# One decoder layer on eight cores: tile 2's norm applied behind w_in, and six steps put elsewhere in the program order

### What is the reference?

```python
def layer(x, pool_hist, conv_hist, start_pos, mk, mv, ...):      # D_MODEL 1024, 2048 tokens a prompt
    h = rmsnorm(x, g_mix)
    u = h @ w_in                                   # 1024 -> 1536
    a, val, gate = u[..., :512], u[..., 512:1024], u[..., 1024:]
    glu = val * jax.nn.sigmoid(gate)
    a_ext = jnp.concatenate([pool_hist, a], axis=1)      # 15 old rows (sample tokens; zeros for prompts)
    g_ext = jnp.concatenate([conv_hist, glu], axis=1)    # 30 old rows
    ya = pool_mixer(a_ext, start_pos, ...)         # trailing means over 2/4/8/16 rows, minus the row, 128x128 maps
    yb = conv_mixer(g_ext, ...)                    # depthwise conv of 31 taps, LayerNorm, SiLU
    x = x + jnp.concatenate([ya, yb], axis=-1) @ w_out
    x = x + cross_attn(rmsnorm(x, g_attn), mk, mv, w_q, w_o)   # 4 heads of 256, 256 memory tokens
    h = rmsnorm(x, g_ffn)
    x = x + (jax.nn.silu(h @ w_gate) * (h @ w_up)) @ w_down    # 1024 -> 2816 -> 1024
    return x, a_ext[:, -15:], g_ext[:, -30:]
# mk, mv = rmsnorm(mem, g_mem) @ w_k, @ w_v ; the result is rmsnorm(x, g_final)
```

### What was edited?

Six kinds of steps are moved. The old rows of the sample tokens (`samph`, `samp`) are loaded ahead of tile 4's x and worked off in two halves, one before w_out of tile 2, one in w_in of tile 4. The load of the folding weights (`load_ring(8..11)`, w_qt) stands behind GpSimd's second pooling group of tile 4 in place of the fourth. Squares and first sums of the norms (`sq`, `tree`) of mixer tiles 2 and 4 and of attention block 2 are at other steps. The output step (2, 7) of attention stands behind the transposes. The pieces of w_o for the sample tokens cost 2.0 units in place of 1.2, which spaces them wider in the feed-forward part. The last of w_out's steps of tile 3 are split 5 and 3 around the last convolution. With `RAW = 3`, tile 2 is multiplied by the gain alone ahead of w_in, and the norm's factor is applied by VectorE as w_in's results leave PSUM (8 products for `g` and `v`, 4 for `a`, which ScalarE copied before).

```diff
-RAW = 2
+RAW = 3
@@ first_steps
+            if (t, c) == (0, 3):
+                yield "sq", "n1", 2, 0
...
-    yield "sq", "n1", 2, 0
     yield "sq", "n1", 2, 1
     for t in range(2):
         for c in range(4):
             yield "a", t, c
-            if (t, c) == (0, 3):
+            if (t, c) == (1, 0):
                 yield "tree", "n1", 2
-            if (t, c) == (1, 1):
-                yield "sum", "n1", 2
-                yield "rs", "n1", 2
-    yield "load", "mem"
     for k in range(8):
         yield "h", 2, k
+    yield "load", "mem"
     yield "pool", 0
     yield "pool", 1
     yield from conv_steps(0)
+    yield "sum", "n1", 2
+    yield "rs", "n1", 2
@@ second_steps
         yield "v", 2, c
+        yield "ev", 2, c
         yield "tanh", 2, c
...
     yield "pme", 0
-    for c in range(4):
-        yield "ae", 2, c
@@ third_steps
-    yield "sq", "n1", 4, 0
-    yield "sq", "n1", 4, 1
+    yield "samph",
+    yield "samp", 0
     for j in range(8):
         yield "wo", 2, j
-        if j == 2:
+        if j == 1:
+            yield "sq", "n1", 4, 0
+            yield "sq", "n1", 4, 1
+        if j == 3:
             yield "tree", "n1", 4
-        if j == 4:
+        if j == 5:
             yield "sum", "n1", 4
@@ last_steps
-    yield "samph",
...
+        if c == 1:
+            yield "samp", 1
     yield "sq", "n2", 1, 0
     yield "sq", "n2", 1, 1
-    yield "samp",
     yield "tree", "n2", 1
-    for j in range(4):
+    for j in range(5):
         yield "wo", 3, j
     yield from conv_steps(4)
     yield "sum", "n2", 1
-    for j in range(4, 8):
+    for j in range(5, 8):
         yield "wo", 3, j
-        if j == 5:
+        if j == 6:
             yield "lnsum", 4
...
         yield "h2", 1, j
+        if j == 2:
+            yield "sq", "n2", 2, 0
+            yield "sq", "n2", 2, 1
+        if j == 7:
+            yield "tree", "n2", 2
@@ attn_steps
         if u == 17:
             yield "pv", 2, 6
-            yield "pv", 2, 7
         if u >= 2:
             yield "tr", u - 2
+        if u == 17:
+            yield "pv", 2, 7
...
@@ sample_tokens
-    return out + [(("s_w", i), 1.2) for i in range(8)] + [(("s_xs",), 0.0)]
+    return out + [(("s_w", i), 2.0) for i in range(8)] + [(("s_xs",), 0.0)]
@@ gpsimd, step pool
-                        if t == 4 and i == 3:
+                        if t == 4 and i == 1:
                             e.wait_ge(*dv.at(("samp",)))
                             e.wait_ge(*mm.at(("kv", 1, 3)))
                             for r in range(8, 12):
                                 load_ring(r)
@@ sync, step kv
                     if w == 1 and i == 3:
+                        load(d_sp, 0, spv.rearrange("p c b k -> p (c b k)"), sp_d)
+                        load(d_sc, 0, scv.rearrange("p c b k -> p (c b k)"), sc_d)
                         for q in range(4):
                             e.wait_ge(*s_kv[q].at(1))
-                        e.wait_ge(*mm.at(("kv", 1, 3)))
                         load(d_x[4][0], 0, X[4], xtile(x_d, 4))
-                        load(d_sp, 0, spv.rearrange("p c b k -> p (c b k)"), sp_d)
-                        load(d_sc, 0, scv.rearrange("p c b k -> p (c b k)"), sc_d)
```

More of the change, by code:

```diff
@@ L392, in attn_steps @@
             yield "h2s",
-            yield "sq", "n2", 2, 0
-            yield "sq", "n2", 2, 1
         if u == 3:
-            yield "tree", "n2", 2
-        if u == 4:
             yield "sum", "n2", 2
@@ L400, in attn_steps @@
             yield "sq", "n2", 3, 0
-        if u == 5:
+        if u == 4:
             yield "sq", "n2", 3, 1
@@ L934, in rstd @@
                 if kind == "n1" and i > 1:
-                    e.wait_ge(*dv.at(("at", 0, 3) if i == 2 else ("h", i - 1, 7)))
+                    e.wait_ge(*dv.at(("at", 0, 3) if i == 2 else ("at", 2, 3) if i == 3 else ("h", i - 1, 7)))
                 elif kind == "n2" and i == 3:
@@ L999, in scalar @@
                     n = NCOL[t]
-                    tg = tgv[(t if t < RAW else c) % 2][:, 0:n]
+                    tg = tgv[(t if t < 2 else c) % 2][:, 0:n]
                     use(SILU)
@@ L1078, in scalar @@
                     if w == 0:
-                        e.wait_ge(*dv.at(("glu", 1, 3)))
+                        e.wait_ge(*dv.at(("glu", 2, 3)))
                     else:
@@ L1188, in vector @@
                     if t < RAW:
-                        e.wait_ge(*d_x[t][k // 4].at(0))
+                        e.wait_ge(*d_x[t][k // 4 if t < 2 else 0].at(0))
                         e.tensor_scalar(out=h_of[t][:, k, :], in0=X[t][:, k, :], scalar1=ccol(C_GMIX + k), scalar2=None,
@@ L1237, in vector @@
                     e.wait_ge(*ac.at(("rs", "n1", t)))
-                    for key, out, done in ((("g", t, c), tgv[t], ("gs", t, c)), (("v", t, c), vs[t], ("vs", t, c))):
+                    for key, out, done in ((("g", t, c), tgv[(t if t < 2 else c) % 2], ("gs", t, c)),
+                                           (("v", t, c), vs[(t if t < 2 else c) % 2], ("vs", t, c))):
                         e.wait_ge(*mm.at(key))
@@ L1254, in vector @@
                     e.wait_ge(*ac.at(("tanh", t, c)))
-                    tg = tgv[(t if t < RAW else c) % 2]
+                    tg = tgv[(t if t < 2 else c) % 2]
                     if t < RAW:
                         e.wait_ge(*dv.at(("vs", t, c)))
-                        e.scalar_tensor_tensor(out=g_of[t][:, c, 30:30 + n], in0=tg[:, 0:n], scalar=1.0, in1=vs[t][:, 0:n], op0=ALU.add,
+                        e.scalar_tensor_tensor(out=g_of[t][:, c, 30:30 + n], in0=tg[:, 0:n], scalar=1.0, in1=vs[(t if t < 2 else c) % 2][:, 0:n], op0=ALU.add,
                                                op1=ALU.mult).then_inc(*dv.up(("glu", t, c)))
@@ L1274, in vector @@
                     e.wait_ge(*mm.at(st))
+                    if t == 2 and c == 0:
+                        e.wait_ge(*gp.at(("ah", 2)))
                     e.tensor_tensor(out=a_of[t][:, c, 15:15 + n], in0=psf(st)[:, 0:n], in1=rs1_of[t][:, 0:n], op=ALU.mult).then_inc(
@@ L1278, in vector @@
                     e.wait_ge(*d_sp.at(0))
+                    e.wait_ge(*d_sc.at(0))
                     for i in range(4):
@@ L1282, in vector @@
                 elif what == "samp":
-                    e.wait_ge(*d_sc.at(0))
-                    for c in range(4):
+                    cs = (2 * st[1], 2 * st[1] + 1)
+                    for c in cs:
                         e.tensor_tensor(out=scv[:, c], in0=scv[:, c], in1=ccol(C_CW + 31 * c, 30).unsqueeze(1).to_broadcast([128, NS, 30]),
                                         op=ALU.mult).then_inc(*dv.up(("scw", c)))
-                    for c in range(4):
+                    for c in cs:
                         e.wait_ge(*dv.at(("scw", c)))
                         e.tensor_reduce(out=hcon[:, c, :], in_=scv[:, c], axis=AX.X, op=ALU.add).then_inc(*dv.up(("hc", c)))
-                    for c in range(4):
+                    for c in cs:
                         e.wait_ge(*dv.at(("hc", c)))
```

### What did one profiled run look like?

How to read it: one execution, slowest core, us unless ns; L and a number is a source line. 1 busy time by engine, 2 the same in 40 slices (tenths; PEclk the granted TensorE clock), 3 DMA queues, 4 the chain that set the end, 5 groups by cost and what they waited for, 6 DMA issues and landing times.

```text
span 862.6 us, 15703 instructions; the slowest of 8 cores (851.5 to 862.6 us)
## 1 busy us (share of the span) xinstructions
PE 810.8 (94%) x5180; PEld 449.7 (52%) x5197; DVE 505.2 (59%) x1008; ACT 319.1 (37%) x548; POOL 213.7 (25%) x304
## 2 busy tenths in 40 slices
PE   2989999998698999999999999999999999999995
PEld 1445656555454444445555555555555555555552
DVE  2586657587567996732124898577966841243212
ACT  2346464774628645311122231334114312223111
POOL 2148764658187000321000111001110110000000
PEclk9999999999899999999999999999999999999998
DMA  8948784604836802899984588533874643000101
GB/s 200 189 120 227 137 186 124 230 2 94 131 66 95 150 1 57 160 199 210 169 146 74 86 147 175 96 49 51 169 160 62 96 92 128 1 1 40 41 1 77
DMA packets 34799, 95.72 MB, mean 111 GB/s; under 512 B 4352, under 2 KB 10240, under 8 KB 32768
## 3 DMA queue, kind: packets, MB, share of 16 engines
q0 software_dynamic: 22608, 52.05, 39.5%
q1 hardware_dynamic: 11248, 39.03, 13.7%
q10 hardware_dynamic: 864, 3.64, 1.2%
HBM read 121.84 MB, written 17.23 MB: 161 GB/s over the span
## 4 chain that ended last, share of the span: by engine, by line
PE 82%; DMA 8%; DVE 5%; issue 2%; ACT 1%; SPq 1%; DVEq 0%; POOL 0%; ACTq 0%; POOLq 0%
PE ps L719 53%; PE ps L875 18%; PE ps L762 9%; DMA arena<-x 4%; DVE arena L1157 3%; DMA arena<-w_qt 2%; PE ps L773 1%; DMA arena<-arena 1%; DMA arena<-w_o 1%; SPq L1671 1%; PE ps L847 1%; DVE arena L1181 0%; ACT arena L987 0%; DVE arena L1183 0%; PE ps L818 0%
## 5 line engine op out<-in xcount | busy, mean ns | idle before, releaser
L719 PE MATMUL ps<-arena 128*128 128x416 bf16 (+3 forms) x2785 | 507.8, 341 | 10.3 <-DVE arena L1183 4.0
L719 PEld LDWEIGHTS ps<-arena 128*128 128x128 bf16 x2802 | 268.2, 98 | 238.9 <-issue 13.7
L875 PE MATMUL ps<-arena 128*128 128x416 bf16 (+1 forms) x880 | 156.5, 338 | 0.0
L1133 ACT ACTIVATE arena<-ps 128x416 f32<-128x416 f32 (+1 forms) x110 | 56.6, 514 | 235.3 <-PE ps L719 169.0
L1412 DVE TENSOR_TENSOR arena<-ps,arena 128x416 bf16<-128x416 f32 (+1 forms) x110 | 64.6, 587 | 132.9 <-PE ps L719 109.5
L875 PEld LDWEIGHTS ps<-arena 128*128 128x128 bf16 x880 | 85.7, 98 | 66.8
L1157 DVE SCALAR_TENSOR_TENSOR arena<-arena 128x416 bf16<-128x416 f32 (+9 forms) x160 | 97.2, 659 | 20.4 <-ACT arena L949 20.4
L762 PE MATMUL ps<-arena 128*128 128x416 bf16 (+1 forms) x480 | 90.9, 346 | 18.7 <-DVE arena L1190 17.4
L1472 DVE SCALAR_TENSOR_TENSOR arena<-arena 128x256 f32<-128x256 bf16 x252 | 104.5, 478 | 3.2 <-DMA arena<-ck 2.9
L762 PEld LDWEIGHTS ps<-arena 128*128 128x128 bf16 x480 | 47.4, 100 | 60.0 <-issue 26.3
L1552 POOL TENSOR_TENSOR arena<-arena 128x430 f32<-128x430 f32 (+7 forms) x50 | 50.6, 1012 | 55.8 <-DVE arena L1275 28.7
(11 more groups left out here) (118 smaller groups left out, 527.8 us busy)
## 6 DMA issues: line engine op xcount, KB each, us to landing
arena<-w_gu POOLq DMA_DIRECT2D x44, 256.0 KB, 15.5
arena<-arena SPq DMA_DIRECT2D x40, 223.0 KB, 5.7
arena<-ck POOLq DMA_DIRECT2D x32, 256.0 KB, 4.7
arena<-cv POOLq DMA_DIRECT2D x32, 256.0 KB, 4.5
y<-arena SPq DMA_DIRECT2D x8, 832.0 KB, 7.0
arena<-x SPq DMA_DIRECT2D x3, 1664.0 KB, 11.6
arena<-w_down POOLq DMA_DIRECT2D x2, 2048.0 KB, 52.7
arena<-x SPq DMA_DIRECT2D x4, 832.0 KB, 9.8
```

Source lines behind the costliest of these rows:

```text
L719: ins = e.matmul(out=out, lhsT=l, rhs=r, start=(n == 0), stop=(n == len(pairs) - 1))
L875: ins = e.matmul(out=b[:, 0:n], lhsT=dn[j][:, 128 * d:128 * d + 128], rhs=inter[:, j, 0:n], start=(j == 0), stop=(j == NJ - 1))
L1133: e.activation(out=sgv[:, 0:n], in_=psf(key)[:, 0:n], func=AF.Silu).then_inc(*ac.up(("free",) + key, ("sg", f, j)))
```

### How long did it take before?

| what | value |
|---|---|
| time, 3 runs | median 873.78 us (867.88 to 985.22) |
| the profiled execution | 864.23 us, span 862.6 us (cores 851.5 to 862.6 us) |
| TensorE busy | 810.8 us (94%) |
| VectorE busy | 505.2 us (59%) |
| ScalarE busy | 319.1 us (37%) |
| GpSimd busy | 213.7 us (25%) |
| chain that ended last | TensorE 82%, DMA 8%, VectorE 5% |

### What did the forecast say?

TensorE is busy 94% of the span; the gain lies in its idle time ahead of 300 us, where its feeders bind the mixer. 6.5 + 0.5 + 3 = 10 us off about 869 us gives 860 us, range 852 to 869 us.

### What happened to the run time?

The kernel now needs 0.51% more time.

The changed kernel takes 872.97 us (median of 9 runs) against 868.39 us for the kernel before in the same comparison. The ratio, taken from the runs in which neither die was slowed, is 1.0051, 95% interval 1.0035 to 1.0067: slower by half a per cent, where 860 us were forecast.

What follows compares the result with a forecast made beforehand.

Steps and rivals of the forecast that it cites:

- the meeting of the two transfers: Tile 4: the earlier w_qt transfer meets the shifted copies; one reason for keeping 6.5 us of 10.6 us at most.
- 10.6 us at most: Around w_qt's folding: 6.7 us of idle time plus a fifth of 19.3 us of matmuls; 6.5 us was kept.
- the other side: Late w_qt transfers and old-row work delay tile 4's copies by 5 us, tile 2's evictions cost 4 us: 871 us.
- The gain for w_qt's product: Where the keys' weights are folded: w_qt issued near 200 us, not 216.39, removes TensorE's waits; 6.5 us kept.
- the SiLU that was named: ScalarE is busy with tile 4's SiLU until about the earlier transfer's time, a reason for keeping only 6.5 us.
- Tile 2 behind w_in: Raw tile 2 removes most of a 4.0 us wait; GpSimd's tile 0 pooling and four evictions leave 0.5 us.
- The other moves: Attention's squares (2.1 us), output step (1.4 us), slower w_o pieces (half of 2.1 us): 4.5 us, 3 us kept.
- The old-row work in VectorE's queue: Late in the queue, it and the w_qt transfers would delay tile 4's shifted copies by 5 us.

### Why was the prediction wrong?

The forecast was 860 us, 10 us less than about 869 us, from three terms: 6.5 us from loading the folding weights w_qt earlier, 0.5 us from multiplying tile 2's norm in behind w_in, 3 us from moved steps in attention and in the sample tokens' work. The measured time rose by 4.6 us, from 868.39 to 872.97 us. On a second chip, where each part was put back, the rise was 5.0 us, and the three terms came out as 7.6 us of loss, 3.7 us of loss and 6.2 us of gain.

**The main cause: w_qt's transfer was put right in front of tile 4's last shifted copies, and both share the DMA engines.** The convolution of tile 4 waited 10.7 us on the slowest core for copies that had cost 2.4 us of waiting before; the slowest copy took 17.0 us from issue to landing in place of 5.6 us. With w_qt's transfer back at its old place alone, the kernel took 864.42 us where the changed one took 872.03 us on the same chip: 7.6 us. With it one pooling group later than in the change, issued 4 to 5 us behind the last copy, it took 858.81 us (before: 867.21 us) and on no core did the convolution wait for its copies, or the product for w_qt, for more than 1.0 us. So the early load was not wrong, its place was. While TensorE stood, the DMA engines were 89% busy; once the copies had landed, they were 1% busy. The Trainium skill, page "DMA: Bandwidth & Descriptors", section "Issuing engines are not separate DMA queues", says that transfers issued by different engines run on the same 16 DMA engines and interleave. By that rule a copy issued from SyncE shares the engines with GpSimd's 2 MB, and the trace agrees: the copies issued around and behind the start of w_qt's transfer took longer one after another, from 6.4 to 17.0 us.

**Step by step.**

- The step that failed is the price of the meeting of the two transfers. The prediction saw it ("the earlier transfer meets tile 4's shifted copies"), but took it into the deduction from 10.6 us at most to the 6.5 us it kept, and gave a delay of 5 us only as the other side. Against the kernel with w_qt's transfer at its old place, the stage with the copies is 14.7 us longer and the next one 6.1 us shorter (medians of the cores), and the time is 7.6 us longer: the term of 6.5 us of gain was a loss of 7.6 us. The kernel before had what an estimate needs: w_qt took 18.6 us from its first issue to its last landing, with no shifted copies beside it, and the second half of the convolution could start at 206.1 us. Issued near 200 us, as the prediction had it, w_qt would be on its way until about 219 us; if the last copy landed only with it, TensorE would wait some 12 us. That is an estimate from these rows.
- The gain for w_qt's product was itself foreseen about right. The stage from tile 4's convolution to the end of that product shrank by 6.1 us against the kernel with w_qt's transfer at its old place, and by 4.3 us against the kernel before, net of a moved step. ScalarE was the next limit, as expected, but not by the SiLU that was named: TensorE waited 2.2 us for it to take the product's own results out of PSUM (L1092).
- Tile 2 behind w_in was foreseen as 0.5 us of gain and costs 3.7 us: with tile 2 normed ahead of w_in again the kernel took 868.30 us in place of 872.03 us, and with w_qt's transfer at its old place in both, 860.79 us in place of 864.42 us. That TensorE would meet GpSimd's pooling of tile 0 and four more evictions was seen; the price wasn't. All eight cores have a wait of 2.4 us ahead of w_out, which the profile puts on six of them to the pooling outputs that stand behind tile 2's evictions, and smaller waits came ahead of it (0.2 us on core 1, 2.2 us on core 4). The granted clock from 76 to 92 us was 0.83 on core 1 and 0.79 to 0.94 on the eight cores, where the kernel before had 1.00 on all of them. Taking the pooling outputs out first removed that wait and let tile 1's convolution start 1.6 us earlier; the time fell by some 2.4 us, which is not clear of noise.
- The other moves were foreseen as 3 us and are worth 6.2 us: with both parts above put back the kernel took 860.79 us against 867.01 us before. The term was 4.5 us by its rows and was cut to 3 us with no row that called for it: the waits of about 2 and 1.4 us on ScalarE in attention had been there on all eight cores and went on all eight. And it missed that the fifth w_out step ahead of tile 4's convolution gives the copies 1.4 us more, against the old wait of 2.4 us. How the 6.2 us divide over the moves was not measured.
- The old-row work in VectorE's queue, named as a part of the other side, is cleared: it stayed in place in the kernel with w_qt put back, where no core waited more than 1.0 us for the copies.

The prediction named both faults in its other side, with 5 us for the copies and 4 us for the evictions, so the mechanism was seen and its price was not. By its own terms that side adds up to about 868 us and not to the 871 us that it gave. The range, 852 to 869 us, was too narrow above, since it took the new collision as a shade on a gain and not as a term of its own.

What stays open: why the first die ran at a mean clock of 0.971 in the first profile of the changed kernel and at 0.982 on another chip. Part of it is not the pause, which both dies had and which begins at about 210 us: from 108 to 168 us the four cores of the first die had 0.95 or 0.96 in the first profile and 1.00 on the other chip, and the second die had 1.00 both times. The loss of 5.0 us on the other chip came without it.

### What carries over to other kernels?

Before a load is moved forward, list what is in flight in the stretch that it lands in and what waits for that. In this kernel a copy of 223 KB that TensorE needed within some 7 us was issued behind 2 MB of weights from another engine, and TensorE stood for 10.7 us; with the load behind the last copy, though the issuing engine was free earlier, both were in time. Taking a norm off the front of a product moves work into the evictions behind it, and here these stood ahead of the evictions that the next product was waiting for.

### What did the runs show of the hardware?

- Transfers of about 223 KB each landed in 3.5 to 5.6 us with no weight load beside them, and in up to 17.0 us when four transfers of 512 KB had been issued from another engine 1 to 3 us ahead. The last of them did not overtake the weights: it landed when the DMA share fell from 0.89 to 0.01.
- Pauses can cost more than their length. On core 1 of the changed kernel 2.6 us of idle time between 76 and 92 us came with a granted clock of 0.83 there. Behind the 10.7 us pause the clock was 0.55, and 64 convolution matmuls took 5.18 us, where 128 of them took 5.58 us without a pause. The Trainium skill, page "TensorE: Matmul & The Clock Gate", section "Part 1: The HAM clock gate", says that TensorE gets 1.2 GHz when it has been idle and 2.4 GHz when busy; the trace agrees, with 0.64 and 0.55 during and behind the pause, and 1.00 from 76 to 92 us in the kernel before, which had no pause there.
- The same short pauses did not cost the same everywhere. In the kernel with w_qt's transfer at its old place all eight cores had the same four waits of 0.5 to 2.4 us between 65 and 96 us (4.7 us together), and the granted clock from 76 to 92 us was 1.00 on two cores, 0.89 on four and 0.79 on two. At the same 11.4 us of busy time, core 1 began 63 matmuls in that stretch and core 7 began 43.
- Two faults in different stages added up almost exactly (7.6 and 3.7 us alone, 11.2 us together), though other waits of several microseconds lay between them.
